# Moving the meta-query rows of each attention head into the head's own first slots

### What is the reference?

```python
h = concatenate([meta, x], axis=1)                 # 16 + 1024 tokens
...
k = concatenate([k_nope, k_rope], axis=-1)         # 96 columns a head
q, k = rmsnorm(q), rmsnorm(k)                      # then rope
y_mla = block_attention(q, k, v)                   # softmax(q k^T / sqrt(96)) v, 8 heads
y = concatenate([rmsnorm(y_lru), rmsnorm(y_mla)], axis=-1)
h = h + y @ w_out
gate, up = split(rmsnorm(h) @ w_ffn_up, 2, axis=-1)
gate = dwconv(gate, conv_ffn_w, conv_ffn_b, left=1)   # 3 taps, reaches one token back
h = h + (silu(gate) * up) @ w_ffn_down
return h[:, N_META:]
```

### What was edited?

The jobs x0, x1 and x2 of head h leave slots 4, 5 and 6 of head h - 1 and go to slots 0 and 1 of head h itself: x0 in slot 0, x1 and x2 in slot 1. The jobs a5 to a15 move up into the places left free. For head 0 the three jobs leave the preparation ahead of the slots; in head 7 they are new. The softmax of the meta rows in head 7 follows: the collected rows are first brought by a further DMA from x_all into x_row, VectorE takes the maximum in slot 3 (before: slot 1), ScalarE the exponent in slot 4 after that slot's own exponents (before: at the start of slot 2), VectorE the sum and the scaling in slot 4 (before: slot 3). The transposes xt go from slot 4 to slot 5, meta_pv from slots 5 and 6 to slots 6 and 7. The order of the DMA queue of SyncE changes accordingly.

```diff
--- before.py
+++ after.py
@@ -1006,16 +1006,17 @@
 
 
     PREPARE = {0: ("tq0", "", "", "tq1"), 1: ("", "tk0", "", ""), 2: ("tk1", "", "a0", "a1"), 3: ("a2", "a3", "a4", "tm"),
-               4: ("a5", "x0", "a6", "a7"), 5: ("a8", "x1", "a9", "a10"), 6: ("a11", "x2", "a12", "a13"),
+               4: ("a5", "a6", "", "a7"), 5: ("a8", "a9", "a10", ""), 6: ("a11", "a12", "a13", ""),
                7: ("a14", "a15", "am", "r"), 8: ("", "", "", "")}
-    META_QUERIES = {4: ("xt", "", "", ""), 6: ("", "", "", "xo")}
+    CURRENT = {0: ("", "x0", "", ""), 1: ("x1", "", "x2", "")}
+    META_QUERIES = {5: ("xt", "", "", ""), 7: ("", "", "", "xo")}
     NONE = ("", "", "", "")
 
     def side_jobs(h, s):
 
         places = [None] * 4
-        for plan, head in [(PREPARE, h + 1), (META_QUERIES, h)]:
-            if 0 <= head < HEADS and not (plan is META_QUERIES and h != HEADS - 1):
+        for plan, head in [(PREPARE, h + 1), (CURRENT, h), (META_QUERIES, h)]:
+            if 0 <= head < HEADS and not (plan is META_QUERIES and h != HEADS - 1) and not (plan is CURRENT and h < 0):
                 for i, kind in enumerate(plan.get(s, NONE)):
                     if kind:
                         assert places[i] is None
@@ -1088,14 +1089,18 @@
         def _(sp):
             for h in range(HEADS):
 
-                wait_read(sp, ("x2", h))
-                sp.dma_start(x_all[2 * h:2 * h + 2], x_one).then_inc(sem["x_in"], 16)
-
                 wait_read(sp, ("r", h))
                 sp.dma_start(f32(q_h[h % 2][QK:QK + 1, 0:SEQ].rearrange("p (t n) -> p t n", n=P)), f32(r_row))\
                   .then_inc(sem["row_in"], 16)
-                if h:
+
+                wait_read(sp, ("x2", h))
+                sp.dma_start(x_all[2 * h:2 * h + 2], x_one).then_inc(sem["x_in"], 16)
+                if 0 < h < HEADS - 1:
                     recip_row(sp, h - 1)
+            sp.wait_ge(sem["x_in"], 16 * HEADS)
+            sp.wait_ge(sem["pv_done"], G - 3 * SLOTS)
+            sp.dma_start(x_row, x_all).then_inc(sem["x_row_in"], 16)
+            recip_row(sp, HEADS - 2)
 
             sp.wait_ge(sem["side_done"], number[("tm", HEADS - 1)] + 1)
             for k in range(KD):
@@ -1169,11 +1174,6 @@
                     if h >= 2:
                         act.wait_ge(sem["y_mul"], h - 1)
                     nc.scalar.activation(o_sb[0:VD + 2], o_ps[0:VD + 2], ACT.Copy).then_inc(sem["o_read"], 1)
-                    if h == HEADS - 1:
-
-                        act.wait_ge(sem["x_max"], 1)
-                        nc.scalar.activation(x_row, x_all, ACT.Exp, bias=x_v[QK:QK + NX, 3, 0:1], scale=SCALE)\
-                          .then_inc(sem["x_exp"], 1)
                 js = side_jobs(h, s)
                 for j in js[0:2]:
                     if j:
@@ -1193,6 +1193,11 @@
                     else:
                         ins = nc.scalar.activation(e_h[g % 3], s_ps(g), ACT.Exp, scale=SCALE)
                     ins.then_inc(sem["e_hi"], 1)
+                if h == HEADS - 1 and s == 4:
+
+                    act.wait_ge(sem["x_max"], 1)
+                    nc.scalar.activation(x_row, x_row, ACT.Exp, bias=x_v[0:NX, 3, 0:1], scale=SCALE)\
+                      .then_inc(sem["x_exp"], 1)
                 for j in js[2:4]:
                     if j:
                         job(j)
@@ -1279,13 +1284,13 @@
                 if h >= 1 and s == (7 if h < HEADS else 2):
                     dve.wait_ge(sem["recip_in"], 16 * h)
                     nc.vector.tensor_tensor(y_of(h - 1), rb, o_sb[0:VD], ALU.mult).then_inc(sem["y_mul"], 1)
-                if h == HEADS - 1 and s == 1:
-
-                    dve.wait_ge(sem["x_in"], 16 * HEADS)
-                    x_m = x_v[QK:QK + NX, 3, 0:1]
-                    link(nc.vector.tensor_reduce(x_m, x_all, AX.X, ALU.max))
-                    nc.vector.tensor_scalar(x_m, x_m, -SCALE, None, ALU.mult).then_inc(sem["x_max"], 1)
                 if h == HEADS - 1 and s == 3:
+
+                    dve.wait_ge(sem["x_row_in"], 16)
+                    link(nc.vector.tensor_reduce(x_v[0:NX, 3, 0:1], x_row, AX.X, ALU.max))
+                    nc.vector.tensor_scalar(x_v[0:NX, 3, 0:1], x_v[0:NX, 3, 0:1], -SCALE, None, ALU.mult)\
+                      .then_inc(sem["x_max"], 1)
+                if h == HEADS - 1 and s == 4:
 
                     dve.wait_ge(sem["x_exp"], 1)
                     link(nc.vector.tensor_reduce(x_v[0:NX, 3, 1:2], x_row, AX.X, ALU.add))
@@ -1360,8 +1365,8 @@
             def place_job(h, s, js, i):
                 if js[i]:
                     job(js[i])
-                elif h == HEADS - 1 and s in (5, 6):
-                    meta_pv(4 * (s - 5) + i)
+                elif h == HEADS - 1 and s in (6, 7):
+                    meta_pv(4 * (s - 6) + i)
 
             def scores(g, c):
                 h, s = divmod(g, SLOTS)
```

### What did one profiled run look like?

How to read it: one execution, slowest core, us unless ns; L and a number is a source line. 1 busy time by engine, 2 the same in 40 slices (tenths; PEclk the granted TensorE clock), 3 DMA queues, 4 the chain that set the end, 5 groups by cost and what they waited for, 6 DMA issues and landing times.

```text
span 1449.0 us, 17245 instructions
## 1 busy us (share of the span) xinstructions
PE 1367.9 (94%) x6918; PEld 1147.0 (79%) x6918; DVE 727.3 (50%) x1002; ACT 525.9 (36%) x698; POOL 241.1 (17%) x133
## 2 busy tenths in 40 slices
PE   6989996899999996999799999999999999999998
PEld 5988995566666673778698988888888989898886
DVE  6766749677777753646324242434333342424243
ACT  6577624466666663434320212111121202121210
POOL 0000124100000000343230312212121304032100
PEclk9999899699999996899899999999999999999999
DMA  5101100000000023000210202111110102020103
GB/s 198 52 26 37 66 1 0 1 2 8 9 9 16 9 88 146 29 29 1 87 58 30 87 14 72 37 50 43 43 58 29 58 29 87 1 86 18 41 1 116
DMA packets 21062, 64.25 MB, mean 44 GB/s; under 512 B 5426, under 2 KB 6130, under 8 KB 18196
## 3 DMA queue, kind: packets, MB, share of 16 engines
q1 hardware_dynamic: 20644, 63.29, 12.9%
q10 hardware_dynamic: 368, 0.27, 0.1%
HBM read 59.20 MB, written 4.23 MB: 44 GB/s over the span
## 4 chain that ended last, share of the span: by engine, by line
PE 51%; DVE 0%; ACT 0%; issue 0%; DVEq 0%
PE banks L100 17%; PE banks L101 17%; PE banks L102 17%; DVE a_l L1862 0%; DVE ffn_act L1858 0%; ACT a_h L1824 0%; DVE h L1871 0%; DVEq L1857 0%
## 5 line engine op out<-in xcount | busy, mean ns | idle before, releaser
L100 PE MATMUL banks<-hn_h,up_h 128*128 128x342 f32 (+1 forms) x880 | 308.8, 351 | 1.7 <-PEq L1478 1.7
L101 PE MATMUL banks<-hn_l,up_h 128*128 128x342 f32 (+1 forms) x880 | 308.4, 350 | 0.0
L102 PE MATMUL banks<-hn_h,up_l 128*128 128x342 f32 (+1 forms) x880 | 307.8, 350 | 0.0
L100 PEld LDWEIGHTS banks<-hn_h,up_h 128*128 128x128 f32 x880 | 166.6, 189 | 17.2 <-POOL up_l L1504 1.8
L1871 DVE TENSOR_TENSOR h<-banks,h 128x512 f32<-128x512 f32 x176 | 121.8, 692 | 114.6 <-PE banks L102 114.6
L101 PEld LDWEIGHTS banks<-hn_l,up_h 128*128 128x128 f32 x880 | 166.9, 190 | 15.4
L102 PEld LDWEIGHTS banks<-hn_h,up_l 128*128 128x128 f32 x880 | 166.5, 189 | 15.7
L100 PE MATMUL banks<-dn_h,a_h 128*128 128x512 f32 x352 | 137.8, 391 | 3.7 <-DVE a_l L1862 3.7
L102 PE MATMUL banks<-dn_h,a_l 128*128 128x512 f32 x352 | 137.6, 391 | 0.0
L101 PE MATMUL banks<-dn_l,a_h 128*128 128x512 f32 x352 | 137.6, 391 | 0.0
L1789 POOL TENSOR_TENSOR dn_l<-dn_raw,dn_h 128x1024 fp32r<-128x1024 f32 x22 | 52.9, 2405 | 480.4 <-ACT dn_h L1822 480.4
(11 more groups left out here) (257 smaller groups left out, 2476.1 us busy)
## 6 DMA issues: line engine op xcount, KB each, us to landing
up_raw<-in_w_up SPq DMA_DIRECT2D x22, 1024.0 KB, 5.0
dn_raw<-in_w_down SPq DMA_DIRECT2D x22, 512.0 KB, 3.5
win_raw<-in_w_in SPq DMA_DIRECT2D x11, 512.0 KB, 3.4
x_tm<-in_x_tm SPq DMA_DIRECT2D x8, 512.0 KB, 4.2
wo_raw<-in_w_out SPq DMA_DIRECT2D x16, 256.0 KB, 4.3
h<-in_x_tm SPq DMA_DIRECT2D x8, 512.0 KB
out<-h SPq DMA_DIRECT2D x16, 256.0 KB, 2.0
sum_recip<-recip SPq DMA_DIRECT2D x7, 256.0 KB, 3.5
```

Of the source, the lines that this page charges most:

```text
L100: nc.tensor.matmul(out, w_h, x_h, start=first, stop=False)
L101: nc.tensor.matmul(out, w_h, x_l, start=False, stop=False)
L102: return nc.tensor.matmul(out, w_l, x_h, start=False, stop=last)
```

### How fast was the old version?

| what | value |
|---|---|
| time, 3 runs | 1456.98 us median (1450.76 to 1458.52) |
| profiled execution: its own time | 1450.76 us |
| profiled execution: span in the trace | 1449.0 us |
| mean granted TensorE clock | 0.967 |
| TensorE busy | 1367.9 us (94%) |
| VectorE busy | 727.3 us (50%) |
| ScalarE busy | 525.9 us (36%) |
| GpSimd busy | 241.1 us (17%) |

### What did the forecast say?

The prediction took TensorE's order plus its waits to bound attention, and VectorE's maxima head 0's preparation. Its terms, -2.05 + 1.0 + 1.5 + 2.0, gave +2.5 us on 1456.98 us; it put the likeliest time at 1458.5 us, between 1450 and 1466 us.

### Did it help?

| kernel | median of the runs | lowest to highest |
|---|---|---|
| before | 1456.98 us | 1450.76 to 1458.52 |
| changed | 1464.06 us | 1463.61 to 1465.38 |

A forecast was written before the change was run, and what follows sets the result against it.

The forecast's parts named there:

- the sum (+2.5 us): Whole kernel: -2.05 + 1.0 + 1.5 + 2.0 us, added to a median of 1456.98 us.
- slower by over 0.5%: Whole kernel: the outcome of a clearly slower time, given a chance of 0.16.
- Head 0's preparation gets 2.05 us shorter: Preparation of head 0: VectorE's two waits for TensorE, 1.37 and 0.68 us, should go, -2.05 us.
- x0 and x1 push both sides of the wait for o_sb by the same time: Heads 0 to 6: the 1.29 us wait hangs on ScalarE's order after tk0 and stays; jobs only change place.
- Slots 4 to 6 lose 0.15 us a head: Slots 4 to 6: waits for VectorE become a little more frequent, estimated +1.0 us over seven heads.
- Head 7 gains the three jobs, +1.5 us: Head 7: two jobs at 0.71 us each and about 0.1 us for the short one.
- The wait ahead of xt grows from 1.31 to about 3.3 us, +2.0 us: Head 7: x_row's exponent stands behind slot 4's own, sum and scaling follow, while xt wants the result one slot later only.
- The strongest way to be faster: Slots 0 and 1: x jobs fill waits, seven heads each 1.3 us shorter, about 1448.5 us; faster by over 0.5%: 0.12.
- The likeliest time was put 1 us below median plus sum: Whole kernel: likeliest time put at 1458.5 us, since the profiled execution was at the low end of the runs.

### Why was the prediction right in its range and direction and too low in its size?

The change moved the three jobs that make each head's two meta-query rows (x0, x1, x2) from slots 4 to 6 of the head before into slots 0 and 1 of the head itself, and the softmax of these rows in head 7 to a later place. **The main cause of the 7.1 us (1456.98 to 1464.06, ratio 1.0059, 1.0035 to 1.0083) is the new place of the jobs in heads 0 to 6.** With these places alone, and head 7's jobs and softmax left as they were, the kernel took 1464.03 us against 1456.83 (ratio 1.0048, 1.0031 to 1.0066). With the later softmax alone it took 1458.47 us against 1456.65 (1.0013, 1.0003 to 1.0023). The prediction said 1458.5 us with a range of 1450 to 1466; the time lies in it, on the side of the sum (+2.5 us), but the sum was less than half of what came, and slower by over 0.5% had been given a chance of only 0.16. No step foresaw the loss in the first slots; the range holds the time by its width.

Lengths below are taken between ScalarE's copies of a head's output, o_sb, each made in slot 2 of the next head. From the first transposes of head 0's preparation to the first copy the changed kernel took 67.33 us against 63.38 in a second trace of the kernel before: 4.0 us lost. The next five heads lost 2.8 us, the following one 0.1, and the last, with the softmax, 1.2 (48.04 against 46.85): 8.0 us in these two traces, where the two medians of the changed kernel are 7.1 and 8.3 us above those of the kernel before. Point by point:

- **Head 0's preparation gets 2.05 us shorter.** Right: VectorE's maxima ran without gaps, and from the first transposes to the first scores it took 18.53 us in place of 20.81.

- **In slots 0 to 2, x0 and x1 push both sides of the wait for o_sb by the same time, so it stays, and the heads 0 to 6 lose nothing there.** This step failed. It weighed the time of the jobs and the order of ScalarE, and left out the PSUM banks. Side jobs alternate between two banks, and each waits until the one two before it has been read. The order was tq0, tq1, tk0, tk1; now it is tq0, x0, tq1, x1, tk0, x2, tk1. So tk0 waits for the read of tq1 where it had waited for that of tq0, and tk1 for that of tk0 where it had waited for that of tq1. The read of tq1 stands behind the exponents of slot 0 on ScalarE, and ends with a low part on VectorE, as that of tk0 does. The trace names these reads as what the transposes waited for; no run used more banks or another order of the jobs.

- **Head 0 was not looked at for this, and it was the largest single item.** There the first exponent also needs a table load of 1.28 us on ScalarE, in both kernels. In the changed one tq1 is copied at 279.57 us and its low part made at 280.28, and tk0, whose bank is free only then, waited 2.76 us; before, the longest wait of a transpose there was 0.38 us. Behind the wait the granted clock fell: 0.54 over 284 to 289 us, where the kernel before has 1.00. From the first scores of head 0 to the copy of o_sb it took 48.80 us against 42.75. Of the 6.05 us, about 1.5 are the three jobs that came out of the preparation; the other 4.5 are wait and clock (the division between the two wasn't measured by itself). They more than eat up the 2.3 us won ahead of it. With only head 0's jobs put back into the preparation, the wait was 0.38 us, the clock 1.00, and the stretch 43.24 us; the kernel took 1462.03 us against 1456.65, 5.4 us lost in place of 7.1 (the intervals of the two overlap). Of the eight traces taken of all kernels, the four with a wait of 1.9 us or more at this place (all those with head 0's jobs in its own slots) have a clock of 0.50 to 0.80 in 284 to 289 us, and the four without it have 1.00.

- **Slots 4 to 6 lose 0.15 us a head, since the a jobs no longer have x jobs between them.** Wrong place. Slots 4, 5 and 6 of a middle head became shorter by 0.73, 0.71 and 0.08 us, 1.52 us for the 1.48 us of jobs that left them, with no new wait. The loss is in slots 0 to 2, whose times in that head were 3.58, 2.39 and 5.19 us before and 4.28, 3.44 and 5.40 after: 1.96 us more for 1.46 us of jobs. There tk0 and tk1 start 0.44 and 0.67 us behind the product ahead of them, where 0.24 had been usual, and the trace has tk1 wait 0.28 us for the read of tk0. Over heads 1 to 5 a head took 34.95 us in place of 34.39, 2.8 us in all, where 0.75 had been estimated. A small part of that is one more effect in head 6: its first scores waited 0.16 to 1.03 us for the DMA that brings the row made by r, in four of the five traces with the new places and in none of the three with the old. Why only there, no run shows.

- **Head 7 gains the three jobs, +1.5 us.** Nearly right: its jobs of 512 keys take 0.69 us each (521.10 to 521.79), and no transposes stand between them there, so no transpose waits. Its slots 0 to 2 became 1.70 us longer for 1.46 us of jobs, as the wait for o_sb grew from 1.16 to 1.38 us. From o_sb of head 5 to that of head 6 it took 32.63 us against 32.51; that length holds one set of the three jobs in both kernels, so only the added waiting shows in it.

- **The wait ahead of xt grows from 1.31 to about 3.3 us, +2.0 us.** Right: it was 3.28 us, and 3.29 with the later softmax alone, which cost 1.8 us. Putting the exponent ahead of slot 4's own exponents brought it to 0.71 us and the kernel to 1460.71 us against 1456.65. What the step left out is a short fall of the clock behind the wait: in all four traces with a wait of 3.28 us or more ahead of xt the clock stood at 1.2 GHz for about 3 or 7 us after it (541 to 545 us in the changed kernel), and with 0.71 us it did not fall there. With 1.31 us it fell in two traces of three.

- **The strongest way to be faster, that the x jobs would fill waits in slots 0 and 1 and close that for o_sb,** happened in a small part: it went from 1.29 to 1.03 us, and the new waits of the transposes took more than that. Its price doesn't come out of its own numbers either: seven heads at 1.3 us are 9.1 us, which from 1458.5 us gives 1449.4 and not 1448.5.

- **The likeliest time was put 1 us below median plus sum, because the profiled execution of before was a fast one.** That was a step in the wrong direction: the median already was the typical time. The fast trace differs from a typical one in head 7, by a shorter stretch of low clock (40.76 us against 46.85 from one copy of o_sb to the next; 14 us at 1.2 GHz against 27), not in anything that the change touches in heads 0 to 6.

The Trainium skill, "Perfetto Trace Analysis", section "Matmuls", asks that independent groups of products rotate through different PSUM banks, so that the reading of one overlaps the products of the next; here the rotation is over two banks only, and the trace agrees: tk0 goes to the bank of the job two ahead of it, and with x0 and x1 put between that job is tq1, whose reading was not over; 2.76 us stand open. On the clock, the Trainium skill, "TensorE: Matmul & The Clock Gate", section "A second HAM failure mode: psum-queue depth-cycling", reports a kernel whose clock swings between two levels because TensorE idles shortly and often as it cycles through PSUM banks. The fall in head 0 has the same source of idle time, a bank that isn't free, but here it was one wait, 2.76 us, with 0.54 against 1.00 behind it; the frequent waits in heads 1 to 6 (0.28 and 1.03 us in each) left the clock at 1.00.

What stays open: why the long low stretch in head 7 is about 14 us in two traces (the first of before, and the one with head 0's jobs back in the preparation) and about 24 us in the other six. The small products of meta_pv and the loads of wo_raw and h run beside each other there, and no run kept them apart. The outcome doesn't hang on it: the places alone and the second trace of before have the same length there (46.86 and 46.85 us) and still differ by 7.5 us ahead of it, counted from head 0's first transposes.

### What carries over to other kernels?

When a job is put into an order that rotates through few buffers, write down the new order of the buffers and ask for each neighbour whose read it now waits for; the job's own time is the smaller part. Look at the first pass separately: here it alone held a table load of 1.28 us, and a wait of 2 to 3 us there was followed by a stretch of low clock, where the same jobs in the later heads brought a wait of 0.28 us and no fall. And take two traces of the kernel before, or compare with one near its median, before a difference of a few microseconds is put down to a place.

### What did the runs show of the hardware that was not expected?

- A single wait of 1.92 to 2.76 us of TensorE, a few microseconds after its clock had risen to 2.4 GHz, was followed by a fall to 1.2 GHz: in the changed kernel the clock stood at 1.2 GHz from about 282 to 288 us. The waits of 1.0 to 1.3 us ahead of the products with o_sb, in every head, were not: 316 to 526 us show 1.00 with them in every trace.
- In head 7 a shorter wait was followed by a fall in two traces of three: behind the 1.31 us ahead of xt the clock stood at 0.57 over 4 us in the second trace of before (530 to 534 us) and in that of the places alone (537 to 541 us), and it did not fall there in the first trace of before. So these runs show no length of a wait from which on the clock falls.
- The long low stretch of head 7 came with TensorE busy all the time: about 14 us in two traces, about 24 us in six.
- The same program, with the same waits, spent 40.76 or 46.85 us between the same two instructions in head 7; the one had 14 us at 1.2 GHz there, the other 27.
